# Four turnings moved from TensorE to SyncE's transposing DMAs, and the bias rows in bf16 by SyncE

### What does this kernel compute?

```python
h = rms_norm(x, g_pre)
proj = h @ w_in                                     # 1024 -> 8448
(aq, ak, av, ag, rq, rk, rv, rg, cb, cc, cx, cg, merge) = jnp.split(proj, ...)
ya = sliding_window_attention(aq, ak, av, sinks, rel_bias, valid) * jax.nn.silu(ag)
yr = retention(rq, rk, rv, valid, pos) * jax.nn.silu(rg)
yc = short_conv_mixer(cb, cc, cx, conv_w, valid) * jax.nn.silu(cg)
branches = jnp.stack([ya, yr, yc], axis=2)
branch_out = jnp.einsum('blgc,gcd->blgd', branches, w_branch)
mixed = jnp.sum(sigmoid(merge) * branch_out, axis=2) @ w_out
x = x + rms_norm(mixed, g_post)

# attention, by blocks of 128 queries against 256 keys
s = einsum(q, k) * 64 ** -0.5 + bias[bucket(dist)]  # 8 heads
p = exp(s - m) / (sum(exp(s - m)) + exp(sink - m))
o = p @ v
# retention, by blocks of 128
q = rotate(q, pos); k = rotate(k, pos) * 128 ** -0.5
inner = (einsum(q, k) * decay) @ v                  # 4 heads
chunk_kv = einsum(k, v, zeta)
state = gamma * state + chunk_kv
o = group_norm(inner + cross(q, state, xi))
```

### Which lines change?

From the second chunk on, nT, yaT, yrT and rkT are no longer matmuls. SyncE issues a transposing DMA in their place, from SBUF to SBUF: hD for the input (one of 128 x 1024 a block), aD and rD for the two results (128 x 512 a block), kD for the rotated keys (one a head, all blocks of the chunk). The table TURN names the first chunk of each; PT stays with TensorE in all chunks. Each kind has three semaphores in turn, so at most three of a kind are under way. The keys get a buffer kt4 of their own, the pool of bf16 buffers has 11 in place of 15 and now also holds what aD and rD write, and the weights have 12 semaphores in place of 16. The scratch of the bias rows is bf16, and SyncE reads it back in place of GpSimd. The diff is cut: the same wait for the input stands in the two value projections as in "pj", and yrg is changed as yag is.

```diff
@@ -208,7 +208,27 @@
        'yrT': 5.63,
        'one': 0.75,
        'out0': 0.36,
-       'out1': 0.42}
+       'out1': 0.42,
+       'hD': 0.3,
+       'pD': 2.8,
+       'pDPV': 7.5,
+       'aD': 0.8,
+       'aDg': 2.6,
+       'kD': 0.2,
+       'kDr': 1.8,
+       'rD': 0.6,
+       'rDg': 2.6}
+TURN = {"nT": 1, "PT": 99, "yaT": 1, "yrT": 1, "rkT": 1}
+DMA_OF = {"nT": "hD", "PT": "pD", "yaT": "aD", "yrT": "rD", "rkT": "kD"}
+
+
+def turn_of(kind, c, a):
+
+    if c.meta or c.r < TURN[kind] or (kind == "PT" and c.k == 0 and a[0] == 0):
+        return kind
+    return DMA_OF[kind]
+
+
 RSQRT = 8
 S_AT = [-0.58, 3.65, 6.51, 12.54, 17.84, 23.61, 33.74, 39.04]
 KV_AT = [1.18, 6.25, 24.69, 25.17]
@@ -289,8 +309,11 @@
             put(q - LAG["nrs"] + k * LAG["rstep"], "nrs", c, k)
         for b in range(c.nb):
             put(q + b * step - LAG["nmul"], "nmul", c, b)
-            put(q + b * step, "nT", c, b)
-            put(q + b * step + .1, "hTe", c, b)
+            if turn_of("nT", c, b) == "hD":
+                put(q + b * step + LAG["hD"], "hD", c, b)
+            else:
+                put(q + b * step, "nT", c, b)
+                put(q + b * step + .1, "hTe", c, b)
 
     def project(p, nm, t, c):
         if nm in ("rq", "q", "ag", "rg", "cg", "cb", "m") and not c.full:
@@ -311,6 +334,8 @@
             elif nm in ("rk", "rq"):
                 put(p + .1, "rtA", c, (nm, t))
                 put(p + (0.15 if c.i < 2 else LAG["rtB"]), "rtB", c, (nm, t))
+                if nm == "rk" and turn_of("rkT", c, t) == "kD":
+                    put(p + LAG["kD"], "kD", c, t)
             elif nm in ("ag", "rg", "cg"):
                 put(p + .1, "gtA", c, (nm, t))
                 put(p + LAG["gtD"], "gtD", c, (nm, t))
@@ -419,24 +444,33 @@
...
-                p += LAG["PT"]
-                put(p, "PT", c, (b, g))
-                put(p + .1, "pte", c, (b, g))
-                p += LAG["PV"]
+                if turn_of("PT", c, (b, g)) == "pD":
+                    put(p + LAG["pD"], "pD", c, (b, g))
+                    p += LAG["pDPV"]
+                else:
+                    p += LAG["PT"]
+                    put(p, "PT", c, (b, g))
+                    put(p + .1, "pte", c, (b, g))
+                    p += LAG["PV"]
                 put(p, "PV", c, (b, g))
                 put(p + .1, "yae", c, (b, g))
                 if g == 1:
-                    q = max(p + LAG["yaT"], at[("ag", 3)] + 2.0) + .01 * b
-                    put(q, "yaT", c, b)
-                    put(q + .1, "yag", c, b)
+                    if turn_of("yaT", c, b) == "aD":
+                        put(p + LAG["aD"], "aD", c, b)
+                        put(max(p + LAG["aD"] + LAG["aDg"], at[("ag", 3)] + 2.0) + .01 * b, "yag", c, b)
+                    else:
+                        q = max(p + LAG["yaT"], at[("ag", 3)] + 2.0) + .01 * b
+                        put(q, "yaT", c, b)
+                        put(q + .1, "yag", c, b)
 
         for c in lead + [cur]:
             k0, r0 = at[("rv", 0)], at[("rq", 3)]
             for b in range(c.nb):
                 if not last_state(c, reals, b):
                     p = k0 + (KV_AT if i else FIRST["kv"])[b] - (1.0 if c.meta else 0.0)
-                    put(p, "rkT", c, b)
-                    put(p + LAG["kte"], "kte", c, b)
+                    if turn_of("rkT", c, b) == "rkT":
+                        put(p, "rkT", c, b)
+                        put(p + LAG["kte"], "kte", c, b)
                     p += LAG["kv"]
                     put(p, "kv", c, b)
@@ -458,8 +492,12 @@
                 for b in range(c.nb):
                     q = max(z + LAG["rfin"] + RFIN_AT[b], at[("rg", 3)] + 1.6 + .01 * b)
                     put(q, "rfin", c, b)
-                    put(q + LAG["yrT"], "yrT", c, b)
-                    put(q + LAG["yrT"] + .1, "yrg", c, b)
+                    if turn_of("yrT", c, b) == "rD":
+                        put(q + LAG["rD"], "rD", c, b)
+                        put(q + LAG["rD"] + LAG["rDg"], "yrg", c, b)
+                    else:
+                        put(q + LAG["yrT"], "yrT", c, b)
+                        put(q + LAG["yrT"] + .1, "yrg", c, b)
         for t in range(4):
             put(at[("cx", t)] - .2, "hal", cur, t)
         if i + 1 < len(reals):
@@ -527,7 +565,8 @@
 
 RING_KB = 40
 LEAD = [0.0, []]
-N_WSEM = 16
+N_WSEM = 12
+N_TURN = 3
 
 
 def build_program(nseq=2, nblk=16, depth=2):
@@ -554,7 +593,7 @@
     wb_h = nc.dram_tensor("w_bf16", [depth, total], BF16)
     xs_d = nc.dram_tensor("xs", [max(depth - 1, 1), nseq, SL, D], F32).ap()
     xm_d = nc.dram_tensor("xm", [max(depth - 1, 1), NM, D], F32).ap()
-    G_h = nc.dram_tensor("Gscr", [8, 384], F32)
+    G_h = nc.dram_tensor("Gscr", [8, 384], BF16)
 
     metas, reals = make_chunks(nseq, nck, depth)
     jobs, tiles, uses, starts = make_order(metas, reals)
@@ -633,7 +672,7 @@
         "br": lambda c, a: [ends(c, "mixe", a)],
         "o": lambda c, a: [ends(c, "zq", a)],
     })
-    NF, NK, NX = 11, 15, 5
+    NF, NK, NX = 11, 11, 5
     f_of = Slots(order, place, NF, {
         "rtA": lambda c, a: [ends(c, "rtB", a), ends(c, "rtB", a)],
         "gtA": lambda c, a: [ends(c, "gtD", a)],
@@ -647,14 +686,17 @@
         "tme": lambda c, a: [] if c.meta else [ends(c, "mixe", a)],
         "cce": lambda c, a: [ends(c, "cxe", a)],
         "kte": lambda c, a: [ends(c, "kv", a)],
+        "aD": lambda c, a: [ends(c, "yag", a)],
+        "rD": lambda c, a: [ends(c, "yrg", a)],
         "rme": lambda c, a: [ends(c, "rO", a)],
-        "rfin": lambda c, a: [ends(c, "yrT", a)],
-        "yae": lambda c, a: [ends(c, "yaT", a[0])] if a[1] == 0 else [],
+        "rfin": lambda c, a: [ends(c, turn_of("yrT", c, a), a)],
+        "yae": lambda c, a: [ends(c, turn_of("yaT", c, a[0]), a[0])] if a[1] == 0 else [],
     })
     km_of = Slots(order, place, 6, {"tme": lambda c, a: [ends(c, "mixe", a)] if c.meta else []})
-    p_of = Slots(order, place, 3, {"ex": lambda c, a: [ends(c, "PT", a)]})
-    pt_of = Slots(order, place, 3, {"pte": lambda c, a: [ends(c, "PV", a)]})
-    h_of = Slots(order, place, 2, {"nmul": lambda c, a: [ends(c, "nT", a)]})
+    p_of = Slots(order, place, 3, {"ex": lambda c, a: [ends(c, turn_of("PT", c, a), a)]})
+    pt_of = Slots(order, place, 3, {"pte": lambda c, a: [ends(c, "PV", a)],
+                                         "pD": lambda c, a: [ends(c, "PV", a)]})
+    h_of = Slots(order, place, 2, {"nmul": lambda c, a: [ends(c, turn_of("nT", c, a), a)]})
     x_of = Slots(order, place, NX, {"xl": lambda c, a: [ends(c, "nmul", a)], "xrl": lambda c, a: [ends(c, "xst", a)]})
     yb_of = Slots(order, place, 3, {"Ybe": lambda c, a: (
         [] if c.meta else [ends(c, "rO", a + 1) if a + 1 < c.nb else ends(reals[c.r + 1], "rO", 0)])})
@@ -717,6 +760,7 @@
...
+        kt4 = sb([128, NB, 512], BF16, "kt4")
...
@@ -739,12 +783,26 @@
 
 
 
+        def landed(key):
+
+            j = rank[key] - 1
+            return d_turn[key[0]][j % N_TURN], 16 * (j // N_TURN + 1)
+
         def at(kind, c, a=None):
             return done[kind], rank[(kind, c.i if c is not None else -1, a)]
 
+        def turned(kind, c, a, copied=None):
+
+            k = turn_of(kind, c, a)
+            if k in d_turn:
+                return landed((k, c.i, a))
+            return at(copied or kind, c, a)
+
         def gone(slot):
 
             end = slot[1]
+            if end is not None and end[0] in d_turn:
+                return landed(end)
             return (done[end[0]], rank[end]) if end is not None else (done["nT"], 0)
 
         def x_gone(slot):
@@ -880,7 +938,8 @@
...
-                    pe.wait_ge(*at("hTe", c, c.nb - 1))
+                    for b in range(c.nb):
+                        pe.wait_ge(*turned("nT", c, b, "hTe"))
...
@@ -953,8 +1014,8 @@
                     r = c.T
                     _, _, kbs, _ = k_blocks(c, b)
                     slot = bank.of[(kind, c.i, a, 0)]
-                    t = pT[pt_of.of[("pte", c.i, a, 0)][0]]
-                    pe.wait_ge(*at("pte", c, a))
+                    t = pT[pt_of.of[("pte" if turn_of("PT", c, a) == "PT" else "pD", c.i, a, 0)][0]]
+                    pe.wait_ge(*turned("PT", c, a, "pte"))
                     pe.wait_ge(*at("ve", c))
                     if not c.meta:
                         pe.wait_ge(*at("car", c))
@@ -989,9 +1050,14 @@
                 elif kind == "kv":
                     r = c.T
                     slot = bank.of[(kind, c.i, a, 0)]
-                    kt = kb[k_of.of[("kte", c.i, a, 0)][0]]
                     vv = Vm if c.meta else big["Vr"]
-                    pe.wait_ge(*at("kte", c, a))
+                    if turn_of("rkT", c, a) == "rkT":
+                        kt = kb[k_of.of[("kte", c.i, a, 0)][0]]
+                        pe.wait_ge(*at("kte", c, a))
+                    else:
+                        kt = kt4[:, a, :]
+                        for h in range(4):
```

(76 more changed lines are left out.)

### What did one profiled run look like?

The page is one execution under the profiler, slowest core; times in us unless marked ns, Lnnn a source line. Parts: engine busy times, 40 slices in busy tenths (PEclk is TensorE's granted clock), DMA queues, the critical chain, the costliest instruction groups (busy, mean ns, idle before and its releaser), DMA issues.

```text
span 2814.4 us, 56489 instructions; the slowest of 8 cores (2801.9 to 2814.4 us)
## 1 busy us (share of the span) xinstructions
PE 2694.5 (96%) x16712; PEld 1348.4 (48%) x17036; DVE 1903.6 (68%) x5043; ACT 1185.6 (42%) x2358; POOL 914.1 (32%) x821
## 2 busy tenths in 40 slices
PE   3799999999999999999999999999999999999996
PEld 2355545445454544544445454544545455454542
DVE  3676767578586766858578586766858577585753
ACT  2344535344353534435344353534435344443422
POOL 1003342433324333332433324332332433224243
PEclk8899999999999999999999999999999999999998
DMA  9969766766678766854545545554545545554352
GB/s 208 179 168 212 228 196 206 216 197 203 189 209 227 208 199 187 222 178 161 193 167 175 177 167 187 180 190 166 198 145 173 201 173 180 180 179 162 140 196 96
DMA packets 129729, 521.82 MB, mean 185 GB/s; under 512 B 15552, under 2 KB 16584, under 8 KB 122120
## 3 DMA queue, kind: packets, MB, share of 16 engines
q1 hardware_dynamic: 121240, 472.49, 50.0%
q0 software_dynamic: 8192, 45.68, 10.7%
HBM read 507.62 MB, written 78.72 MB: 208 GB/s over the span
## 4 chain that ended last, share of the span: by engine, by line
PE 90%; DVE 3%; issue 2%; DMA 2%; another core or an unknown queue 1%; POOL 1%; ACT 0%; SPq 0%; DVEq 0%; POOLq 0%; ACTq 0%
PE ps L888 57%; PE ps L1058 11%; PE ps L1071 8%; PE ps L913 4%; PE ps L948 2%; PE ps L932 1%; DMA w_bf<-wr 1%; PE ps L964 1%; PE ps L901 1%; PE ps L870 1%; PE ps L999 1%; PE ps L975 1%; PE ps L1027 1%; PE ps L986 0%
## 5 line engine op out<-in xcount | busy, mean ns | idle before, releaser
L888 PE MATMUL ps<-hT,wr 128*128 128x512 bf16 x7557 | 1754.5, 380 | 20.6 <-DVE ast L1445 2.4
L888 PEld LDWEIGHTS ps<-hT,wr 128*128 128x128 bf16 x7808 | 741.8, 98 | 843.2 <-issue 23.9
L1164 ACT ACTIVATE k<-ps 128x512 bf16<-128x512 f32 x384 | 228.8, 596 | 635.0 <-PE ps L888 633.3
L1739 POOL TENSOR_TENSOR x<-f,x 128x512 f32<-128x512 f32 (+1 forms) x130 | 183.1, 1423 | 595.4 <-DVE f L1613 595.3
L1587 DVE SCALAR_TENSOR_TENSOR f<-k,ps 128x512 f32<-128x512 bf16 x384 | 255.2, 684 | 162.5 <-PE ps L1058 159.2
L1719 POOL TENSOR_TENSOR f<-f 128x512 f32<-128x512 f32 (+1 forms) x136 | 165.0, 1214 | 503.5 <-DVE f L1587 503.0
L1445 DVE CUSTOM_DVE_ANT_0 f<-ps,bias,nsink 128x256 f32<-128x256 f32 (+2 forms) x520 | 214.6, 469 | 140.0 <-PE ps L932 133.4
L1176 ACT ACTIVATE p<-f,ast 128x256 bf16<-128x256 f32 (+2 forms) x520 | 216.3, 488 | 56.5 <-DVE ast L1445 56.5
L1071 PE MATMUL ps<-wr,mx 128*128 128x512 bf16 x1004 | 228.7, 381 | 4.7 <-POOL mx L1729 3.6
L1729 POOL TENSOR_TENSOR mx<-f 128x512 bf16<-128x512 f32 x128 | 171.8, 1342 | 79.7 <-DVE f L1587 69.4
L1151 ACT ACTIVATE f<-ps 128x512 f32<-128x512 f32 (+1 forms) x204 | 116.0, 571 | 144.8 <-PE ps L888 139.3
(11 more groups left out here) (174 smaller groups left out, 3201.8 us busy)
## 6 DMA issues: line engine op xcount, KB each, us to landing
wr<-w_bf SPq DMA_DIRECT2D x285, 512.0 KB, 4.7
wr<-w_bf SPq DMA_DIRECT2D x120, 768.0 KB, 5.1
wr<-w_bf SPq DMA_DIRECT2D x45, 1024.0 KB, 5.0
wr<-w_bf SPq DMA_DIRECT2D x120, 384.0 KB, 4.8
x<-x SPq DMA_DIRECT2D x64, 512.0 KB, 6.7
x<-xs SPq DMA_DIRECT2D x64, 512.0 KB, 6.5
xs<-x SPq DMA_DIRECT2D x32, 512.0 KB, 7.1
out<-x SPq DMA_DIRECT2D x32, 512.0 KB, 5.2
```

The lines of the kernel that those rows point to most:

```text
L888: ins = e.matmul(ps[slot[0]][:, 0:c.W], lhsT=w[:, k, col:col + 128], rhs=x[:, k, 0:c.W], start=(k == 0), stop=(k == 7))
L1164: e.activation(out=k[:, 0:c.W], in_=ps[slot[0]][:, 0:c.W], func=AF.Tanh, scale=0.5).then_inc(done["tme"], 1)
L1739: e.tensor_tensor(out=x[0:r, hs], in0=z[0:r, :], in1=x[0:r, hs], op=ALU.add).then_inc(done["za"], 1)
```

### How long did it take before?

| what | value |
|---|---|
| time, median of 3 runs | 2809.43 us (2809.03 to 2809.57) |
| span of the profiled execution, slowest core | 2814.4 us (the cores: 2801.9 to 2814.4) |
| TensorE busy | 2694.5 us, 96% |
| VectorE, ScalarE, GpSimd busy | 68%, 42%, 32% |
| mean granted TensorE clock of that core | 0.987 |
| DMA share, GB/s: 0 to 60 us | 0.97, 204 |
| 60 to 120 us | 0.95, 187 |
| 240 to 420 us | 0.77, 217 |
| 420 to 600 us | 0.69, 203 |
| 1500 to 1680 us | 0.52, 176 |
| bias rows, issue to landing | 57.8 us |
| weight tile, issue to landing, median | 4.7 to 5.1 us |
| the chain that ended last | TensorE 90%, VectorE 3%, issue 2%, DMA 2% |

### Faster or slower?

New time over old: 0.9888, so faster.

The changed kernel takes 2777.75 us at the median of three runs (2773.86 to 2783.48). Against the kernel before the ratio is 0.9888, with a 95% interval of 0.9873 to 0.9903: 31 us less (0.0112 x 2809.43), 27 to 36 by the interval. The forecast was 2740 us, 69 us less.

The account below looks back on a forecast made before the run. The prediction took TensorE, busy 96% of the span, to bound the kernel. From 2809 us it took 67 for transposes and 18 at the start, and added 15 for late tiles and weights: 2739, predicted as 2740, range 2700 to 2795 us.

Parts of the forecast that it names:

- the transposes: TensorE's turnings in 15 of 16 chunks: 1184 transposes at 56 ns each leave its program, 67 us less.
- TensorE bounds the kernel, and what leaves it leaves the time: Whole kernel: TensorE is busy 96% of the span, so removed work shortens the time unless something new makes it wait.
- The start: At the kernel's start, bf16 bias rows fetched by SyncE land earlier: 15 to 20 us of TensorE's 29 saved, 18 in the sum.
- Late tiles and late weights give back 10 to 20 us: Mostly first layer: transposing transfers join SyncE's in-order queue between weight loads; 10 to 20 us lost, 15 in the sum.
- the case that went against me: Turnings block SyncE's queue or hold DMA engines several times longer; 15 chunks lose 10 us each, 2874 us; slower 0.10.

### Why was the prediction wrong: the transposes went as forecast, the contention in the first layer was sized at a third?

**TensorE bounds the kernel, and what leaves it leaves the time.** Right where nothing new made it wait. In the second layer, where the DMA engines were half busy before, a chunk is 4.7 us shorter on every core (997.8 us down to 969.4 for six chunks). I had read 56 ns for each transpose from the starts of two groups, and 67 us in all, 4.5 us a chunk; the measured rate is 4.7.

**The start.** Right in kind and size. I had counted 15 to 20 us of the 29 that TensorE stood for the bias rows. With the bias rows alone in bf16 by SyncE the kernel took 2799.3 and 2799.6 us, where the kernel before took 2810.2 to 2816.8 on that chip. The first chunk fell from 161.2 us to 145.6 and the wait from 29.2 to about 14; the DMA engines are busy there, and the rows still take 35.1 us to land.

**Late tiles and late weights give back 10 to 20 us.** This is the step that failed. The place was right, the first layer, but the term, 15 us in the sum, was about three times too small: at the median core it is 40 us, namely 18 in the second chunk (191.3 us where 173.0 was due), 19 in the third to the eighth (991.7 where 973.0 was due), and 3 in the last, which got no shorter. On the slowest core, which is the time, it is more: of the 67 and 16 us, 31 remained, so 52 were given back.

The main cause of the missing gain is that in the first layer the turning transfers land late, and TensorE comes to wait behind them. In the third to the eighth chunk the casting transfers of GpSimd, which share the DMA engines with them, make them late, and that is shown: with the casts of the second layer's weights left out, these chunks of the changed kernel went from 991.7 to 974.8 us, within 2 us of what was due, and the turning of an input block landed after 4.4 us at the median in place of 7.5. Leaving the casts out of the kernel before changed these chunks by 0.2 us, and the changed kernel's lead over it was 46 us without them and 31 with them. In the second chunk the turnings are shown to be the cause too: with the turnings on the DMAs in the second layer only it took 177.7 us at the median in place of 191.3, and the whole kernel had a ratio of 0.9850 (0.9827 to 0.9872), at least as good as with all of them (0.9873 to 0.9903). That it is the first chunk's weight stores and GpSimd's casting loads that delay them there is read from the timeline; no run left those out. With neither the casts nor turnings of the second chunk's own tiles the ratio was 0.977 at one time, and six of eight cores came to 2731.8 to 2736.9 us; the forecast 2740 was for the slowest core, which took 2748.4.

I sized the term by the DMA share before, 0.5 in the second layer and up to 0.77 in the first, and took a turning for little more than its bytes. It is not. SyncE's queue moved 472.49 MB in 50.0% of 2814.4 us before, 2.98 us for each MB on all 16 engines; the 39.35 MB that it moved in addition took 0.626 x 2775.3 - 0.500 x 2814.4 = 330 us, 8.4 us for each MB, 2.8 times as much (0.5 MB of bias rows is in it, and whatever the packets waited for each other). The turnings' own part is told by the size of the packets: their 151,552 packets of 256 B, 38.9 MB on core 0, took 245 of the 330 us, 6.3 us for each MB or 2.1 times as much as before. The rest is 4-byte packets and plain packets, which got slower: 210 ns in place of 203 for those of 4 KB from 340 to 1300 us. The share rose to 0.83 in the first layer and to 0.64 in the second, and of these two only at 0.83 does TensorE wait. I had named transfers that hold the engines several times longer than plain ones, but in the case that went against me, and left them out of the sum.

The Trainium skill has, in Advanced Engine Details and Errata, section X-Bar Transpose (TRN2), that such transposing DMAs are as fast as regular ones, at 350 to 400 GB/s. By an estimate from that figure the turnings would have held the engines for about 100 to 110 us. The trace disagrees, with 39.35 MB in 330 us or 119 GB/s, and 2.1 times the time for each MB in the 256-byte packets alone, and it decides.

**Late how.** I had thought of weights behind a turning at the head of SyncE's queue. The traces show mostly another way: a turning in flight holds its source buffer, and the engine that fills these buffers stops with all its later work. In the changed kernel ScalarE stood for 16.05 us in the second chunk and for 12.12 us in a later one for a bf16 buffer that a turned result held, and TensorE 11.9 and 7.11 us behind it. With the turnings from the third chunk on, VectorE stood for 23.51 us for one of two input buffers, whose turning took 36.6 us to land, and TensorE for 20.61. Direct waits for turned keys came on top (7.4 us in the third to the eighth chunk of core 0).

**What was ruled out.** The 11 buffers and 12 semaphores cost nothing by themselves: the second layer has them and loses nothing, and so has the third to the eighth chunk of the run without casts, within 2 us. Whether 15 buffers would have ridden over the late landings in the first layer was not tried, since SBUF is full with the keys' buffer. It stays open too whether it is the bytes of the casting transfers or their kind that delays the turnings, and why the last chunk kept its 238.8 us where 236.2 were due.

**The clock.** A smaller part of the loss comes by it. In the changed kernel TensorE's waits go with stretches at the lower of its two levels (1.2 GHz): on core 0 from 285.6 to 299.3 us, around the end of the wait of 11.9 us, and from 804.5 to 811.3 us around the end of the one of 7.11. Four matmuls took 1.87 us there at 806.50, where four of the same shape took 1.03 at 797.92. From 240 to 1300 us TensorE was busy for 22 us at the lower level on core 0, and 8 to 20 on the other cores, where the kernel before had 3 us at most. At half the rate that costs 4 to 11 us a core, an estimate from these stretches. The granted clock of core 0 was 0.96 from 240 to 420 us, where the same core of the kernel before had 1.00. Over the span the two kernels' cores have 0.985 to 0.989 and 0.987 to 0.990.

### What carries over to other kernels?

Moving work from a bound engine to the DMAs paid here at the rate of the bound engine's rows only where the DMA engines had room. Size it stretch by stretch, with what a transfer of that kind holds the engines for in place of its bytes: here turning the first layer by matmuls and only the second by DMAs gave a time at least as good as both by DMAs (ratios of 0.9850 and 0.9888 to the kernel before). Ask also which small pool of buffers a transfer in flight holds, and which in-order engine will stand when it lands late.

### What did the runs show of the hardware that was not expected?

- A transposing DMA between SBUF tiles took SyncE itself 1.19 to 1.25 us to issue at the median, by kind, against 0.33 us for the plain weight loads of the same core. Where transfers landed late, SyncE stood in the issue: 10.5 us at the longest in the changed kernel, 27.39 us in the one with the turnings from the third chunk on. The changed kernel's turnings, one line for each kind (durations in ns, shortest, median, longest):

```profile
L1822 SPq DMA_TRANSPOSE k<-k x120: 1188/1197/7672, 229.3 to 2655.2; - x120
L1822 SPq DMA_TRANSPOSE hT<-h x60: 1231/1252/10475, 128.2 to 2467.6; - x60
L1822 SPq DMA_TRANSPOSE kt<-krT x60: 1178/1190/4372, 211.8 to 2559.9; - x60
```

- They travel as small packets: packets under 512 B rose from 15,552 to 174,784. Of the 159,232 more, 151,552 are of 256 B and nearly all others of 4 B. From issue to landing the 128 x 1024 turning took 7.5 us at the median from 340 to 1300 us and 5.2 us from 1400 to 2600, on the same core.
- The loss differs from core to core though all run the same program. TensorE's waits in the third to the eighth chunk were 12 to 27 us, where before they were 2.6 to 3.6, and the second chunk took 178 to 197 us. A change that leaves the median core 43 us faster (2806.5 us down to 2763.7 between the profiled executions) can so leave the slowest 39 us faster, and the time follows the slowest.
